# Output projection and first queries woven by halves, residual rows loaded early, the best key's row gathered ahead of the choice

**Profile.** One profiled execution on the slowest core, in us unless ns is written; L12 is line 12 of the kernel. 1 busy time (PEld: TensorE's weight loads), 2 busy tenths in 40 slices (PEclk: granted clock), 3 DMA queues, 4 the chain that ended last, 5 costly groups with the idle time before them and its releaser, 6 DMA issues. The chain is left out here.

```text
span 622.2 us, 10465 instructions; the slowest of 8 cores (614.4 to 622.2 us)
## 1 busy us (share of the span) xinstructions
PE 476.0 (76%) x4252; PEld 294.9 (47%) x4252; DVE 337.9 (54%) x734; ACT 166.5 (27%) x294; POOL 240.1 (39%) x206
## 2 busy tenths in 40 slices
PE   3596899999999799999999997843535616566555
PEld 1364587787778687877778645521101001000001
DVE  3784866667666657383331121387567475434442
ACT  2438611553165304652332321211001010000000
POOL 0440943032203130144331110077877777778300
PEclk9798999999999989999999998885856557555658
DMA  8721970357025700689030399599999999999993
GB/s 220 258 71 62 279 244 29 68 196 247 3 66 197 247 3 19 187 261 332 37 135 1 99 321 301 205 285 316 335 324 321 338 322 315 332 319 319 332 343 136
DMA packets 31727, 131.03 MB, mean 211 GB/s; under 512 B 4512, under 2 KB 5152, under 8 KB 27968
## 3 DMA queue, kind: packets, MB, share of 16 engines
q0 software_dynamic: 18432, 67.12, 33.0%
q1 hardware_dynamic: 13248, 63.25, 32.2%
HBM read 130.04 MB, written 0.31 MB: 210 GB/s over the span
## 5 line engine op out<-in xcount | busy, mean ns | idle before, releaser
L53 PE MATMUL ps<-h_lo,w_hi 128*128 128x512 f32 x192 | 89.6, 466 | 12.1 <-issue 5.5
L1617 PE MATMUL ps<-out_w,pf_spread 128*64 128x512 f32 x128 | 54.6, 970 | 45.4 <-DVE pf_spread L1804 23.4
L55 PE MATMUL ps<-h_hi,w_hi 128*128 128x512 f32 x192 | 76.7, 399 | 0.0
L54 PE MATMUL ps<-h_hi,w_lo 128*128 128x512 f32 x192 | 76.4, 398 | 0.0
L1793 DVE SCALAR_TENSOR_TENSOR pf_product<-late,pf_h_rows 128x1024 f32<-128x1024 f32 x32 | 39.0, 1224 | 47.9 <-DMA late<-in_down,pf_index 47.8
L1793 DVE SCALAR_TENSOR_TENSOR pf_product<-query_w,pf_h_rows 128x1024 f32<-128x1024 f32 x32 | 38.4, 1222 | 28.0 <-DMA query_w<-in_down,pf_index 28.0
L1534 POOL DMA_INDIRECT query_w<-in_down,pf_index x32 | 34.5, 1079 | 47.5 <-DVE pf_rest L1761 38.1
L1617 PEld LDWEIGHTS ps<-out_w,pf_spread 128*64 128x64 f32 x128 | 10.0, 196 | 89.6 <-DMA out_w<-in_up,pf_index 46.3
L1617 PE MATMUL ps<-pf_up_rest,pf_spread 128*64 128x512 f32 x72 | 30.1, 951 | 28.5 <-DVE pf_spread L1804 15.9
L53 PEld LDWEIGHTS ps<-h_lo,w_hi 128*128 128x128 f32 x192 | 36.8, 192 | 28.5 <-issue 14.5
L97 POOL TENSOR_TENSOR w_lo<-late,w_hi 128x1024 fp32r<-128x1024 f32 x12 | 29.3, 2450 | 35.2 <-ACT w_hi L91 31.7
(11 more groups left out here) (282 smaller groups left out, 933.8 us busy)
## 6 DMA issues: line engine op xcount, KB each, us to landing
late<-in_w_small SPq DMA_DIRECT2D x18, 1024.0 KB, 11.1
late<-in_w_kv SPq DMA_DIRECT2D x24, 512.0 KB, 10.2
late<-in_w_proj SPq DMA_DIRECT2D x3, 2048.0 KB, 10.0
mb_squares<-rows_dram SPq DMA_DIRECT2D x8, 512.0 KB, 7.6
out_w<-in_w_out SPq DMA_DIRECT2D x2, 2048.0 KB, 12.9
query_w<-in_w_query SPq DMA_DIRECT2D x2, 2048.0 KB, 25.5
late<-in_w_query SPq DMA_DIRECT2D x2, 2048.0 KB, 19.7
mb_x<-in_xT SPq DMA_DIRECT2D x4, 512.0 KB, 8.4
```

Source lines behind the costliest of these rows:

```text
L53: pe.matmul(out, w_hi, x_lo, start=first, stop=False)
L54: pe.matmul(out, w_lo, x_hi, start=False, stop=False)
L55: return pe.matmul(out, w_hi, x_hi, start=False, stop=last)
L1617: ins = pe.matmul(ps[halves[half], bank, part], x, weights[:, columns[half]][:, part], start=first, stop=last)
```

**Old kernel.**

| what | value |
|---|---|
| median of 3 runs | 625.96 us (623.67 to 626.1) |
| time of the profiled execution | 624.09 us |
| its span, slowest core (4) | 622.2 us |
| spans of cores 0 to 7 | 617.6, 616.2, 618.5, 614.4, 622.2, 615.9, 616.0, 616.6 us |
| mean granted TensorE clock, cores 0 to 7 | 0.862, 0.872, 0.846, 0.866, 0.848, 0.848, 0.845, 0.846 |
| PE, DVE, ACT, POOL busy | 76%, 54%, 27%, 39% of the span |
| gathers (software queue) | 67.12 MB |
| chain that ended last | DMA 19%, POOL 9%, issue 5%, DVE 4%, PE 2% |
| DMA busy 386 to 396 us and 396 to 404 us, core 4 | 0.99 and 0.16 |
| the same, core 5 | 0.64 and 0.95 |
| the same, core 1 | 0.60 and 0.96 |
| keys, issued at 376.31 us (core 4), to landing | 12.7 us |
| second pair's query products, 32 from 396.22 us | 3.65 us |

**Computes.**

```python
mixed = gates[..., 0, :] * (o_a @ w_proj_a) + gates[..., 1, :] * (o_b @ w_proj_b)
x = x + mixed @ w_out                                   # D_MODEL = 1024
xt = rms_norm(x, norm_ffn_w)
q = (xt @ w_query).reshape(PEER_BLOCK, PEER_HEADS, PEER_QDIM)        # 8 heads, 256 each
s1 = jnp.einsum('phd,hkd->phk', q[..., :PEER_HALF], keys_1)          # 128 keys
s2 = jnp.einsum('phd,hkd->phk', q[..., PEER_HALF:], keys_2)
v1, i1 = lax.top_k(s1, PEER_TOPK)                                    # 16 each
v2, i2 = lax.top_k(s2, PEER_TOPK)
cand = (v1[..., :, None] + v2[..., None, :]).reshape(PEER_BLOCK, PEER_HEADS, PEER_TOPK * PEER_TOPK)
cand_idx = (i1[..., :, None] * PEER_NKEYS + i2[..., None, :]).reshape(cand.shape)
top_s, pos = lax.top_k(cand, PEER_TOPK)
expert_idx = jnp.take_along_axis(cand_idx, pos, axis=-1)
gate = jax.nn.softmax(top_s, axis=-1)
u = expert_down[expert_idx]                                          # 16384 rows of 1024
act = jax.nn.gelu(jnp.einsum('pd,phkd->phk', xt, u), approximate=False)
vv = expert_up[expert_idx]
x = x + jnp.einsum('phk,phkd->pd', gate * act, vv)
```

**Patch.** The residual rows and the gain columns are loaded in `mixers`, beside the first pair, into tiles that live through the kernel. `finish` waits for them alone ahead of the addition. The addition, turn and scaling of the first half of the columns now come while TensorE multiplies the second half, and the second half's turn stands in the middle of the first queries, with two of the second pair's query blocks behind it. Odd pairs' queries use another PSUM bank. The row of the best key pair, which is known once `at1` is written, is gathered by its own index into a new tile, `down_first`; the other seven wait for `index1` as before.

```diff
--- a
+++ b
@@ mixers, SyncE, ahead of the loads of pairs 1 to 3
+            for dst, src in residual:
+                sp.dma_start(dst[:], src).then_inc(residual_in, 16)
             for f in range(1, PAIRS):
@@ finish
-        x1 = sb("x1", [P, HALF])
-        gain_cols = sb("gain_cols", [P, KD // 2, 2])
+        down_first = sb("down_first", [P, D])
+        first_f = sb("first_f", [P, 2])
+        first_both = sb("first_both", [P, 1])
+        first_index = sb("first_index", [P, 1], U32)
-        PROJ_A, QUERY_T, QUERY, ACC, SCORE, SUM, ROWS = 4, 0, 1, 2, 3, 5, 6
+        PROJ_A, QUERY_T, QUERY, ACC, SCORE, SUM, ROWS = 4, 0, (1, 5), 2, 3, 4, 6
-        down_slot = lambda n: query_w[n % DOWN_RING // KD][:, n % KD]
+        down_slot = lambda n: query_w[n % DOWN_RING // KD][:, n % KD] if n % DOWN_RING else down_first[:]
-        pe_done = Steps(sem("pe_done"), ["mixed_0", "mixed_1", "out_0", "out_1", "x1_0", "x1_1", "rows"])
+        pe_done = Steps(sem("pe_done"), ["mixed_0", "mixed_1", "out_0", "x1_0", "out_1", "x1_1", "rows"])
-        dve_made = Steps(sem("dve_made"), ["part_a_0", "part_a_1", "x1_0", "x1_1", "xgT_0", "xgT_1", "xg", "h_rows"])
+        dve_made = Steps(sem("dve_made"), ["part_a_0", "part_a_1", "x1_0", "xgT_0", "x1_1", "xgT_1", "xg", "h_rows"])
@@ SyncE
-            for dst, src in ((x1, x_dram), (gain_cols, gain_cols_dram), (of_half, half_dram), (iota, iota_dram), (place_of, place_dram)):
+            for dst, src in ((of_half, half_dram), (iota, iota_dram), (place_of, place_dram)):
@@ GpSimd
-                if n % KD == 0 and n < DOWN_RING:
+                if n in (1, KD):
                     pool.wait_ge(asked.sem, asked.after("rows", 1 + 2 * (n // KD)))
-                if n % EIGHT == 0:
+                if n == 1 or n % EIGHT == 0:
                     pool.wait_ge(dve_done.sem, dve_done.after(f"index{1 + n // EIGHT % 2}", n // TOP))
-            for n in range(EIGHT):
+            pool.wait_ge(first_made.sem, first_made.after("index"))
+            at_first = bass.IndirectOffsetOnAxis(ap=first_index[:, 0:1], axis=0)
+            pool.indirect_dma_start(down_slot(0), None, down_dram, at_first).then_inc(down_in[0], 16)
+            for n in range(1, EIGHT):
                 down(n)
@@ TensorE
+            def turn_x1(n):
+                dve(f"x1_{n}")
+                turn(x1, X1[n], PARTS[n]).then_inc(pe_done.sem, 1)
@@ TensorE, output products
+                    if n == 1 and i == KD // 2:
+                        turn_x1(0)
                     ins = product(Y[n], mixedT[:, k % 4, k // 4, :], out_w[:, k], i == 0, i == KD - 1, out_part)
                 ins.then_inc(pe_done.sem, 1)
-            for n, part in enumerate(PARTS):
-                dve(f"x1_{n}")
-                turn(x1, X1[n], part).then_inc(pe_done.sem, 1)
+            AHEAD = 2
+            def query_block(p, i):
+                k = IN_PARTS[i]
+                return product(QUERY[p % 2], xgT[:, k % 4, k // 4, :], query_w[p // 2][:, k], i == 0, i == KD - 1, of_pair(p))
@@ TensorE, queries(p)
                     if p == 0 and i == KD - 2:
                         sum_of_squares()
+                    if p == 0 and i == KD // 2:
+                        turn_x1(1)
+                        for ahead in range(AHEAD):
+                            query_block(1, ahead)
                     if p == 0 and i % 4 == 0:
                         dve(f"xgT_{i // 4}")
-                    ins = product(QUERY, xgT[:, k % 4, k // 4, :], query_w[p // 2][:, k], i == 0, i == KD - 1, of_pair(p))
+                    if p != 1 or i >= AHEAD:
+                        ins = query_block(p, i)
@@ VectorE, choose(p)
+                if p == 0:
+                    own("at1")
+                    dve.tensor_copy(first_f[:], place[:, :, 0]).then_inc(first_made.sem, 1)
                 dve.tensor_tensor(cand_few[:], ...).then_inc(done, 1)
+                if p == 0:
+                    dve.wait_ge(first_made.sem, first_made.after("f"))
+                    dve.scalar_tensor_tensor(out=first_both[:], in0=first_f[:, 0:1], scalar=float(KEYS), in1=first_f[:, 1:2],
+                                             op0=ALU.mult, op1=ALU.add).then_inc(first_made.sem, 1)
                 own("few")
                 dve.max(top[:, first], few).then_inc(done, 1)
+                if p == 0:
+                    dve.wait_ge(first_made.sem, first_made.after("both"))
+                    dve.tensor_copy(first_index[:], first_both[:]).then_inc(first_made.sem, 1)
@@ VectorE, residual
-            dve.wait_ge(consts, 112)
+            dve.wait_ge(x1_in, 32)
             for n, part in enumerate(PARTS):
                 dve.wait_ge(pe_done.sem, pe_done.after(f"out_{n}"))
                 dve.tensor_tensor(x1[:, part], x1[:, part], ps[:, Y[n], part], ALU.add).then_inc(made, 1)
-            for n, part in enumerate(PARTS):
                 dve.wait_ge(pe_done.sem, pe_done.after(f"x1_{n}"))
                 dve.tensor_tensor(xgT[:, blocks(n)]..., ALU.mult).then_inc(made, 1)
+            dve.wait_ge(consts, 80)
             own("x1_1")
             dve.tensor_tensor(xg[:], x1[:], gain[:], ALU.mult).then_inc(made, 1)
@@ build
+        x1 = sb("x1", [P, D // 2])
+        gain_cols = sb("gain_cols", [P, KD // 2, 2])
+        x1_in = ctx.enter_context(nc.semaphore("x1_in"))
```

More of the change, by code:

```diff
@@ L143, in mixers @@
 def mixers(nc, ps, x_dram, gain_dram, h_full, h_hi, h_lo, h_tail, w, w_small, consts, to_load, resets_dram,
-           bias_dram, valid_dram, b_merge, rows_dram, ident, ones, o_a, o_b, gates, late, proj_dram, for_finish):
+           bias_dram, valid_dram, b_merge, rows_dram, ident, ones, o_a, o_b, gates, late, proj_dram, for_finish, residual, residual_in):
     HW = 64
@@ L1384, with finish @@
 TOP = 16
-def finish(nc, ps, late, out_w, query_first, out_in, query_in, gates, x_dram, gain_dram, gain_cols_dram, ident, w_query, keys_dram, iota_dram,
+def finish(nc, ps, late, out_w, query_first, out_in, query_in, gates, x1, gain_dram, gain_cols, x1_in, ident, w_query, keys_dram, iota_dram,
            place_dram, half_dram, down_dram, up_dram, out_dram):
@@ L1489, in finish @@
                          + ["total", "inverse", "gate"])
+        first_made = Steps(sem("first_made"), ["f", "both", "index"])
         down_in = [sem(f"down_in{n}") for n in range(DOWN_RING)]
@@ L1560, in queries @@
                 act.wait_ge(asked.sem, asked.after("rows", p))
-                act.copy(q_rows[:, of_pair(p)], ps[:, QUERY, of_pair(p)]).then_inc(act_asked.sem, 1)
+                act.copy(q_rows[:, of_pair(p)], ps[:, QUERY[p % 2], of_pair(p)]).then_inc(act_asked.sem, 1)
                 act.wait_ge(asked.sem, asked.after("turned", p))
@@ L1642, in _ @@
                         act(f"mixedT_{i // 4}")
+                    if n == 1 and i == KD // 2:
+                        turn_x1(0)
                     ins = product(Y[n], mixedT[:, k % 4, k // 4, :], out_w[:, k], i == 0, i == KD - 1, out_part)
                 ins.then_inc(pe_done.sem, 1)
-            for n, part in enumerate(PARTS):
-                dve(f"x1_{n}")
-                turn(x1, X1[n], part).then_inc(pe_done.sem, 1)
             def sum_of_squares():
-                pe.wait_ge(consts, 112)
+                pe.wait_ge(consts, 80)
                 act("squares")
@@ L1807, in _ @@
             dve_done.open(dve)
+            first_made.open(dve)
             dve_made.open(dve)
@@ L1879, in build @@
                    dram["resets"], dram["bias"], dram["valid"], dram["b_merge"], rows_dram, ident, ones, o_a, o_b, gates, late, dram["w_proj"],
-                   ((out_w, dram["w_out"], out_in), (query_w, dram["w_query"][0], query_in)))
-        finish(nc, ps, late, out_w, query_w, out_in, query_in, gates, dram["x_rows"], dram["norm_ffn"], dram["gain_cols"], ident,
+                   ((out_w, dram["w_out"], out_in), (query_w, dram["w_query"][0], query_in)),
+                   ((x1, dram["x_rows"]), (gain_cols, dram["gain_cols"])), x1_in)
+        finish(nc, ps, late, out_w, query_w, out_in, query_in, gates, x1, dram["norm_ffn"], gain_cols, x1_in, ident,
                dram["w_query"][1], dram["keys"], dram["iota16"], dram["place_of"], dram["of_half"], dram["down"], dram["up"], out)
```

**Predicted.** Row gathers were taken to bound the kernel from about 403 us. About 7 us of path plus 1 us for the first row made 8 us, limited by 7.8 us of idleness; taken as 6.5 us: 619.5 us, between 616 and 623.5.

**Effect.** Faster: a run takes 0.5% less time than it did.

| | before | after |
|---|---|---|
| median | 625.96 us | 622.18 us (618.8 to 625.18, 21 runs) |
| ratio to before | | 0.995, 95% interval 0.9933 to 0.9967 |
| span of the slowest core in the profile | 622.2 us (core 4) | 620.4 us (core 1) |

The change makes the kernel 0.5% faster, 3.1 us by the ratio (0.005 of 626). The range of the prediction holds the time; the forecast gain of 6.5 us is twice the measured one.

What follows compares the result with a forecast made beforehand.

Steps and rivals of the forecast that it cites:

- where the end is set: From about 403 us the row gathers bound the kernel; their start at 402.93 counts, and nothing behind it shrinks.
- the first two terms: Before the first queries: 3.5 us of waiting for the last small constant goes, and warm query products save 2.4 us.
- the other cores end 6 us sooner: Cores 1 and 5 start gathering some 9 us earlier, have about 4 us to give, but end 6 us earlier.
- The overlap forecast at 1 to 1.5 us: Between output products and first queries: overlapping additions and turns with products gives another 1 to 1.5 us.
- The early row: First row's gather, asked for ahead of the choice: about 1 us, one 1.18 us issue less some 0.3 us VectorE work.
- The idle stretch: From 395 to 411 us the slowest core's DMA engines idle 7.8 us, all that an earlier start can give back.
- The way to a slower kernel: Early residual loads delay a weight load; gathers amid the last 4 MB of query weights slow later queries: 629 us; slower 0.04.

**Why the prediction had the direction right and the gain twice too large.**

**Main cause: the residual rows no longer wait for the last small constant.** Loading them early and changing nothing else, the kernel took 621.45 us, 0.9919 of before (0.9886 to 0.9951), and the whole change with only that load put back took 624.51 us, 1.001 of before (0.9985 to 1.0034). So the early load carries the gain: alone it gives at least what the whole change gives (0.995), and without it the woven order and the early gather together give none that the interval shows.

**The direction, and where the end is set, were right.** The prediction had the end set by the row gathers, and the gain by how early they start. From 411 to 440 us the gathers keep the DMA engines at 0.99 to 1.00 on all cores before and on seven of eight after. On the mean of the cores the gathers of the chosen rows began 24.92 us behind the first output product before and 22.94 us after; the time fell by 3.1 us (0.995 of 626).

**The step that failed is the size of the first two terms: they were read on the slowest core and put into the time in full.** The prediction took 3.5 us of waiting for the constants and 2.4 us of slow query products from core 4, 5.9 us together. On core 4 they were 3.5 us and 2.1 us (24 products in 4.91 us for 2.81; the prediction put 6.1 us for the 32 products of the first pair, and their rows give 5.99). On the mean of the eight cores they were 1.6 us and 1.1 us, 2.8 us together, and on cores 1 and 5 hardly anything (0.1 us and none, with 24 products in 2.81 us). The path says the same: core 4's first scores came 20.66 us behind its first output product, those of cores 1 and 5 at 14.95 and 14.97 us, and the mean is 17.74 us. With the residual loaded early and nothing else changed the mean is 14.38 us, so the path is worth 6.3 us to core 4, 3.4 us to the mean core and 0.6 us to core 1. That the time lies in the range that was given is owed to the range's width and not to these terms.

**The step that the other cores end 6 us sooner, and so don't matter, was wrong.** It took one profile's order of the cores for a fixed one. The stage ahead of the change moves by more than that between executions: core 1 asked for its output weights at 346.54 us before and at 352.94 us after, as SyncE's rows show.

```profile
346.54 0.80 SPq L417 DMA_DIRECT2D out_w<-in_w_out  x2
```

```profile
352.94 0.80 SPq L419 DMA_DIRECT2D out_w<-in_w_out  x2
```

The first row is of before, the second of after. Core 1, with the least to gain, is the slowest of the profile after with 620.4 us, and was at 616.2 us before; core 4 went from 622.2 to 611.6 us. Over all executions on record it is as plain: in 28 of the kernel before on one chip, core 0 was the slowest in eight, core 2 in seven and core 4 in two, and in 21 of the changed kernel each core was the slowest at least once. The time is that of the slowest of eight, whichever it is. The mean core's span fell by 2.3 us with the whole change and by 3.2 us with the early load alone, and the slowest core's distance from the mean by 1.2 and 1.4 us, by a cause that is not shown.

**The overlap forecast at 1 to 1.5 us was a loss on the path.** With the residual at hand the turns and additions left only 1.1 us to be won ahead of the query products (on the mean of the cores without the weave the output products end at 7.4 us and the first query product begins at 8.5 us). The woven order brings the first query product to 7.6 us, 0.9 us sooner, and then spends more: the second turn (0.44 us) and eight products of the next pair (0.98 us) stand between the halves of the first queries, where TensorE would wait 0.61 us. The first scores come at 14.78 us with the weave and at 14.37 us without it on the mean of the cores, and at 14.65 and 14.05 us on the best core of each. In the time this can't be told: 619.92 and 619.54 us, 0.9943 and 0.9935. With the residual early but no row ahead, the woven order took 622.89 us and the order of before 621.45 us, with intervals that overlap. How much the weave costs in time stays open; that it gains is shown by no run.

**The early row was sized about right as far as its interval tells, but its price was put too low.** The change alone took 624.25 us, 0.9982 of before (0.9953 to 1.0011), where 1 us was forecast. It fills 1.5 us of idle time, but the small VectorE operations for its index push the other seven gathers back by 0.6 us (in the order of before with the residual early, 22.1 to 22.2 us for 21.55), twice the 0.3 us put down for it. In the time with the residual early its gain is not to be seen: 0.9907 of before with the row ahead and 0.9919 without, with intervals of 0.007.

**The idle stretch was not used up.** The prediction let the DMA engines' idle time on core 4 bound the gain, and came near it. After the change 4.3 us are left from 370 to 414 us on the mean core. Part of them lies between the first row's gather and the next, 4.2 us in which a single gather runs.

**The way to a slower kernel did not come.** The prediction named two costs: the early loads could push back a weight load that TensorE waits for, and gathers amid the last query weights could slow the later queries. The first output product began at 372.7 us on the mean of the cores and of seven kernels that load the residual early, and at 372.8 us over three that do not. The last query product ended 35.9 us behind it after and 37.1 us before.

The Trainium skill, page "HBM Reference", section "Specifications (TRN2)", says that the two cores of a pair share the bandwidth of a stack, about 358 GB/s each when both stream. No run here shows the sharing, since in all of them every core gathers; what each core moved stayed below that figure: 304 to 325 GB/s on the eight cores before from 411 to 440 us, at a DMA share of 0.99 to 1.00.

**What to carry to other kernels.**

Where the slowest core is a different one each time, a wait that one core's profile shows is worth nearer what the mean core has of it than what the slowest has (here 5.6 us on the slowest, 2.8 us on the mean, 3.1 us in the time): read the same rows on all cores before summing. Load small operands that a serial stretch needs ahead of a large burst, not behind it; here that alone brought the time to 0.9919 of before. Work woven into the stretch must be shorter than the wait that it fills: 0.98 us of products in a wait of 0.61 us made the path longer.

**What the runs showed of the hardware.**

The same bytes took different time by core. From asking for the output weights to the constants' landing, behind 8 MB, it was 31.4 us on core 1 (346.54 to 377.9) and 34.7 us on core 4 (351.16 to 385.87). The output products end 31.2 us behind the same issue on both, so a difference of 3.3 us in the load decides between no wait and a long one.

TensorE's clock made the wait dearer on five of eight cores, and the length of the wait alone does not tell on which. Before the change the addition began 3.5 us behind the last output product on core 4 and the first 24 query products took 4.91 us; 3.0 us and 4.76 us on core 0; 1.9 us and 4.50 us on cores 6 and 7; 0.9 us and 4.41 us on core 3. On core 2 the wait was 1.9 us as well, and they took 2.81 us, the full rate. These are core 6 and core 2:

```profile
381.31 0.75 DVE L1821 TENSOR_TENSOR pf_x<-pf_x,ps 128x256 f32<-128x256 f32 x2 [10.65 <-DMA pf_place_of<-in_place_of]
...
383.00 4.50 PE L1617 MATMUL ps<-query_w,pf_xgT 128*64 128x256 f32 x24 [0.39 <-DVE pf_xgT L1824]
```

```profile
384.53 0.75 DVE L1821 TENSOR_TENSOR pf_x<-pf_x,ps 128x256 f32<-128x256 f32 x2 [11.61 <-DMA pf_place_of<-in_place_of]
...
386.22 2.81 PE L1617 MATMUL ps<-query_w,pf_xgT 128*64 128x256 f32 x24 [0.39 <-DVE pf_xgT L1824]
```

On core 4 TensorE stood idle from 382.38 to 386.44 us; its granted clock was 0.50 of full, 1.2 GHz, from 386 to 392 us while it multiplied, and 1.00, 2.4 GHz, from 394 us. On core 1 after it was 1.00 from 386 to 396 us. In the three kernels that load the residual late, 15 of 24 cores ran part of the stretch from the first output product to the first scores at the lower level; in the eight that load it early, none of 64 did. The Trainium skill, page "TensorE: Matmul & The Clock Gate", section "Part 1: The HAM clock gate (the "warmup" mystery)", says that the throttled clock is the default and activity releases it. The rows of core 4 agree: the clock came back while the query products ran.

On many cores TensorE also pauses behind the fortieth of the 64 output products, 0.21 us on core 1 after and 1.31 us in the row of the late residual, with nothing that the profile shows ahead of it. What it waits for was not found.
